# Gate's block of w_in ahead of the gates' products, gelu and tanh in pairs, pool's copies ahead of squares

### Which function is being tuned?

```python
h = rmsnorm(x, norm1_g); z = h @ w_in                 # 1024 -> 1536
zx, zg, zp = z[..., :512], z[..., 512:1024], z[..., 1024:]
xc = causal_dwconv(zx, ...)                           # 4 taps
r, i = sigmoid(xc @ wa + ba), sigmoid(xc @ wx + bx)   # 8 heads of 64
a = exp(-8 * r * softplus(-lam))
hl = linear recurrence over time: h = a*h + sqrt(1 - a*a) * (i * xc)
lru_out  = hl * gelu(zg)
pool_out = (causal means of zp over 2, 4, 8, 16 - zp) @ pool_w * pool_scale
x = x + concat(lru_out, pool_out) @ w_out
u = causal_dwconv(rmsnorm(x, norm2_g) @ ffn_up, ...)  # 3 taps, 1024 -> 6144
x = x + (gelu(u[..., :3072]) * u[..., 3072:]) @ ffn_down
y = rmsnorm(x, final_g)
```

### What was edited?

In segments 1 to 4 TensorE does gate's block of w_in before the gates' products, and the banks are numbered so. ScalarE copies pool's results out before the later norm squares, and then takes gelu 0 and 1, tanh of gates 0 and 1, gelu 2 and 3, tanh of gates 2 and 3, where it took eight tanh and then four gelu. On VectorE the norm of a left tile goes from the middle of the recurrence to behind the gated inputs (`f1`), and in segment 4 the last norm goes behind the first taps of ffn_up.

```diff
         number_zp(k, P_ORD)
         number_pool(k)
+        number_zg(k, range(4))
         number_gates(k)
-        number_zg(k, range(4))
...
                     for c in P_ORD:
                         pool_mm(k, c)
-                    gates_mm(k)
                     for i in range(8, 12):
                         w_in_mm(k, i)
+                    gates_mm(k)
                     w_out_mm(k - 1, o[0])
...
-                def gates(k):
+                def gates(k, cs):
...
-                    for c in range(4):
+                    for c in cs:
...
+                    for c in P_ORD:
+                        pool_out(k, c)
                     for j in n1[2:]:
                         n1_sq(j)
-                    for c in P_ORD:
-                        pool_out(k, c)
-                    gates(k)
-                    for c in range(4):
-                        gz_out(k, c)
+                    for cs in ((0, 1), (2, 3)):
+                        for c in cs:
+                            gz_out(k, c)
+                        gates(k, cs)
                     decay(k)
...
                         recurrence(k - 1, (0, 1))
+                        recurrence(k - 1, (2, 3))
+                        f1(k)
                         for j in left[1:]:
                             n2_xn(j)
-                        recurrence(k - 1, (2, 3))
-                        f1(k)
...
-                        if k == NSEG - 1 or len(o) == 4:
+                        if len(o) == 4:
                             n2_xn(o[2])
-                        if len(o) == 4:
                             x1_add(o[3])
...
                 up_taps(0, 1)
+                n2_xn(O_OF[NSEG - 2][-1])
                 up_taps(1, 1)
```

More of the change, by code:

```diff
@@ L1081, in _ @@
                         gz_out(k, 3)
-                        gates(k)
+                        gates(k, range(4))
                         n1_out(n1[2])
```

### What does the profiler show before the change?

One profiled execution on the slowest core, in us unless ns is written; L12 is line 12 of the kernel. 1 busy time (PEld: TensorE's weight loads), 2 busy tenths in 40 slices (PEclk: granted clock), 3 DMA queues, 4 the chain that ended last, 5 costly groups with the idle time before them and its releaser, 6 DMA issues.

```text
span 784.0 us, 11477 instructions; the slowest of 8 cores (776.4 to 784.0 us)
## 1 busy us (share of the span) xinstructions
PE 721.4 (92%) x3690; PEld 361.0 (46%) x3690; DVE 504.4 (64%) x780; ACT 370.9 (47%) x617; POOL 272.8 (35%) x296
## 2 busy tenths in 40 slices
PE   1688796988889999999999999999999999999995
PEld 1235342444444455555555555555555444444442
DVE  2445969587879878788788788788786042222222
ACT  4259684868474555555555555555553021110111
POOL 6046335252525445245344344344346010000000
PEclk9979999899999999999999999999999999999998
DMA  9979369462996425362352142142136743333321
GB/s 193 146 219 199 75 165 212 95 161 68 203 228 172 144 32 76 55 81 26 57 81 32 24 54 29 27 54 29 27 54 132 153 151 118 108 108 108 107 82 54
DMA packets 77212, 81.14 MB, mean 103 GB/s; under 512 B 31712, under 2 KB 61792, under 8 KB 77152
## 3 DMA queue, kind: packets, MB, share of 16 engines
q1 hardware_dynamic: 41424, 55.99, 25.7%
q0 software_dynamic: 35728, 24.42, 23.4%
HBM read 78.66 MB, written 19.32 MB: 125 GB/s over the span
## 4 chain that ended last, share of the span: by engine, by line
PE 76%; DMA 8%; DVE 5%; issue 3%; ACT 3%; POOL 2%; SPq 1%; DVEq 0%; POOLq 0%; ACTq 0%
PE ps L873 33%; PE ps L929 22%; PE ps L867 11%; PE ps L802 5%; PE ps L851 4%; DMA sb_arena<-w_in 4%; DMA x1s<-sb_arena 2%; ACT sb_arena L950 2%; DVE sb_arena L1238 2%; POOL sb_arena L616 1%; ACT L950 1%; DMA sb_H<-sb_arena 1%; DMA sb_xa<-xp 1%; DMA sb_vecs<-vecs 1%; SPq L462 1%
## 5 line engine op out<-in xcount | busy, mean ns | idle before, releaser
L1325 DVE SCALAR_TENSOR_TENSOR sb_arena<-ps,sb_vecs,sb_arena 128x832 f32<-128x832 f32 (+4 forms) x384 | 284.5, 772 | 63.8 <-ACT sb_arena L950 53.8
L873 PE MATMUL ps<-sb_H,sb_xa 128*128 128x418 bf16 (+1 forms) x1536 | 274.6, 339 | 0.4 <-issue 0.4
L950 ACT ACTIVATE sb_arena<-ps,sb_vecs 128x832 f32<-128x832 f32 (+6 forms) x184 | 162.4, 892 | 167.6 <-PE ps L873 135.7
L873 PEld LDWEIGHTS ps<-sb_H,sb_xa 128*128 128x128 bf16 x1536 | 150.2, 98 | 122.9 <-issue 0.8
L641 POOL TENSOR_TENSOR sb_arena<-sb_arena 128x832 bf16<-128x832 f32 (+1 forms) x72 | 125.4, 1742 | 191.7 <-ACT sb_arena L950 156.5
L950 ACT ACTIVATE sb_arena<-sb_arena 128x832 f32<-128x832 f32 (+5 forms) x126 | 102.8, 831 | 179.5 <-DVE sb_arena L1380 157.2
L802 PE MATMUL ps<-sb_H,sb_arena 128*128 128x448 bf16 (+4 forms) x480 | 99.6, 371 | 11.9 <-ACT sb_arena L950 6.6
L562 POOL TENSOR_SCALAR sb_stats<-sb_stats 128x1 f32<-128x1 f32 x51 | 15.5, 304 | 228.3 <-ACT sb_arena L950 227.0
L867 PE MATMUL ps<-sb_H,sb_xa 128*128 128x512 bf16 x384 | 86.6, 379 | 0.0
L1380 DVE TENSOR_TENSOR sb_arena<-ps,sb_arena 128x1024 f32<-128x1024 f32 x17 | 20.8, 1224 | 92.6 <-PE ps L929 92.6
L929 PE MATMUL ps<-sb_arena 128*128 128x512 bf16 x340 | 78.9, 379 | 0.0
(11 more groups left out here) (84 smaller groups left out, 512.4 us busy)
## 6 DMA issues: line engine op xcount, KB each, us to landing
sb_xa<-ffn_up POOLq DMA_DIRECT2D x24, 512.0 KB, 9.7
x1s<-sb_arena SPq DMA_DIRECT2D x17, 512.0 KB, 5.5
sb_arena<-x1s SPq DMA_DIRECT2D x17, 512.0 KB, 4.4
y<-sb_arena SPq DMA_DIRECT2D x17, 512.0 KB, 2.9
sb_xa<-xp SPq DMA_DIRECT2D x16, 512.0 KB, 7.1
sb_arena<-xp SPq DMA_DIRECT2D x16, 512.0 KB, 5.0
sb_arena<-ffn_down POOLq DMA_DIRECT2D x5, 512.0 KB, 12.6
sb_arena<-w_in POOLq DMA_DIRECT2D x2, 1024.0 KB, 26.8
```

Of the source, the lines that this page charges most:

```text
L873: ins = e.matmul(bk[:, SLOT_AT + n0 * i:SLOT_AT + n0 * i + UP_N[i]], lhsT=wt[:, kc, :], rhs=H[:, kc, c0 + n0 * i:c0 + n0 * i + UP_N[i]], s ...
L950: return e.activation(out=out, in_=in_, func=func, **kw)
L1325: e.scalar_tensor_tensor(out=o_, in0=i_, scalar=vcol(V_FCW, a * 48 + ch), in1=o_, op0=ALU.mult, op1=ALU.add).then_inc(s["v_ut"], 1)
```

### How long did it take before?

| what | value |
|---|---|
| time, median of 3 | 786.97 us (785.3 to 788.13) |
| profiled execution | 785.62 us; span of the slowest core 784.0 us |
| PE busy | 721.4 us (92%) |
| DVE, ACT, POOL busy | 64%, 47%, 35% |
| chain that ended last | PE 76%, DMA 8%, DVE 5% |
| granted TensorE clock, 91.75 to 99.58 us | 0.78 |
| granted TensorE clock, 138.97 to 146.99 us | 0.75 |
| granted TensorE clock, 146.99 to 157.35 us | 1.00 |

### What happened to the run time?

The kernel now needs 1.1% more time.

The changed kernel takes 794.62 us, median of six runs (792.29 to 799.01), against 787.21 us for the kernel before in the same runs: a ratio of 1.0112, 95% interval 1.0089 to 1.0135 (the medians alone lie 0.94% apart). The predicted 783.0 us lies on the other side, and the result outside the range. In a few executions, of the kernel before as of the others, the cores of one die or both ran at a lower clock, up to 914.89 us long; the medians of the experiments count them, the ratios leave them out. The profiled execution of the changed kernel took 798.72 us, the second longest of its six; its slowest core, core 6, spans 797.2 us.

A forecast was written before the change was run, and what follows sets the result against it. TensorE in segments 1 to 4 was taken as bound by waits ahead of w_out, on ScalarE freeing PSUM banks and VectorE's recurrence. Terms: 4.4 - 1.9 + 0.2 + 1.3 = 4.0 us gained; predicted 783.0 us, range 779.5 to 787.

The forecast's parts named there:

- segment 1: the last gate tied to gelu 3, a slower clock: Segment 1, w_out: waiting also for gelu 3 and a matmul loses 0.9 us, a slower clock 1 us more; -1.9 together.
- segment 2: no wait behind the square, less late transposes: Segment 2: w_out starts 5.9 us earlier, about 1.5 us of it lost to two delayed transposes; 4.4 us left.
- segments 3 and 4: They gain the norm's 1.28 us on VectorE and give nearly all back to gelu 3; 0.2 us together.
- last stage: a norm less ahead of w_out: Last stage: a norm of 1.28 us leaves the chain ahead of w_out, gaining 1.3 us.
- The gain of 5.9 us in segment 2: With pool's copies first and gate's block in zp's long free banks, w_out starts near 141.1 instead of 146.99.
- the late transposes: Segment 2: the norm now delays two transposes that the next segment reads, losing about 1.5 us.
- The clock's term: Segment 1: TensorE idles some 5 us before w_out, and a slower clock there costs 1 us by estimate.
- the way to 790 us: Lower clock in every segment, about 2 us each, and late transposes holding next segment's first matmuls; slower at chance 0.11.

### Why was the prediction wrong?

**The main cause.** The new order moves TensorE's longest idle time from ahead of gate's block of w_in to right ahead of w_out, and w_out then runs its first microseconds at half the clock. With TensorE kept busy in that wait by repeated matmuls, and nothing else touched, the kernel took 786.8 us instead of 794.62, and the kernel before took 786.55 beside it; w_out itself came down by 4.92 us, from 53.71 to 48.79 in the mean of the cores, where it had 48.33 before the change. Of the 9.06 us that the mean core lost, w_out has 5.38; the repeats brought 2.6 more in segment 2, where GpSimd and VectorE no longer got in each other's way (last section). The granted clock of w_out went from 1.00 to 0.85, 0.89 and 0.88 in three segments of the slowest core with the change, and back to 1.00 with the repeats; four matmuls of 512 columns take 1.91 us at the low level and 1.03 at the high one. The Trainium skill says of it (TensorE: Matmul & The Clock Gate, Part 1): "the default state is throttled, and activity releases the throttle." The trace agrees: w_out is slow where only two matmuls stand between it and 4.60 us without one, and at the full rate after 4.32 us of repeats.

**Where the forecast went wrong.** The prediction added up a gain by parts. Beside it, what the mean of the cores gained in each part, from the profiled execution of either kernel (us; a minus is a loss):

| part | forecast | measured |
|---|---|---|
| segment 1: the last gate tied to gelu 3, a slower clock | -1.9 | -2.3 |
| segment 2: no wait behind the square, less late transposes | 4.4 | -1.3 |
| segments 3 and 4 | 0.2 | -4.5 |
| last stage: a norm less ahead of w_out | 1.3 | -1.0 |
| sum | 4.0 | -9.1 |

Two steps failed above all: the gain in segment 2, and the clock, which was charged in segment 1 alone.

**Why the idle time cost less before.** It lay ahead of gate's block, and the low clock fell on that block: in segment 1 on seven of eight cores (granted clock 0.67 to 0.82), in segment 2 on three (0.70 to 0.77), in segment 3 on two. But w_out had to wait for the recurrence on VectorE as well, and by the time the block was done TensorE had the full clock again. In segment 1 of core 4 the block ended at 99.65 and the last products that w_out reads at 99.43, so a fast block would have gained next to nothing. In segment 3 the block ran at the full clock, and w_out still waited 0.76 us for the products, 1.05 in segment 4. PE, kernel before, core 4:

```profile
91.75 7.90 PE L802 MATMUL ps<-sb_H,sb_arena 128*128 128x448 bf16 x32 [1.60 <-ACT sb_arena L950]
...
177.80 6.21 PE L802 MATMUL ps<-sb_H,sb_arena 128*128 128x448 bf16 x32 [2.19 <-ACT sb_arena L950]
184.78 1.02 PE L851 MATMUL ps<-sb_arena,sb_H 128*128 128x512 bf16 x4 [0.76 <-DVE sb_H L1250]
...
222.65 1.02 PE L851 MATMUL ps<-sb_arena,sb_H 128*128 128x512 bf16 x4 [1.05 <-DVE sb_H L1250]
```

Not all was hidden: in segment 2 of the same core the block took 8.18 us and ended 6 us after the products, so that the 2 us by which it was slower than segment 3's 6.21 put off w_out in full. From the starts and ends of block, products and w_out on every core, the low clock cost the kernel before about 1.5 us over the four segments, by estimate. Now that block comes first at the full clock, TensorE runs dry, and the loss falls on w_out, which hides behind nothing.

**The gain of 5.9 us in segment 2 was read from one core.** Before late transposes were taken off, 5.9 us were to come from a gate that waited 4.56 us for pool's copies, held behind a square. That wait stood on the slowest core of one execution; on three others the same gate waited 2.43, 1.38 and 1.16 us, and four show no such wait. Nor did the copies' place do away with it: with pool's copies moved alone the gates' waits went, but gate's block behind them waited up to 5.9 us instead, and the kernel took 786.12 us, no different from before. From pool's last matmul to w_out the eight cores took 8.9 to 16.7 us before, mean 11.83, and after the change 10.94 in the mean: 0.9 us gained of the 5.9. And pool's matmuls ended 1.3 us later after the change, as the adds for pool's sums kept GpSimd busy for 8.09 us in the mean instead of 6.88 (last section); from the segment's first matmul to w_out it is 31.06 us where it was 30.65. For the late transposes 1.5 us were charged; w_out up to the next segment's first matmul is 0.9 us longer.

**Segment 1 was right in kind.** The forecast was a loss of 0.9 us for the tie of the last gate to gelu 3 and of 1 us for a slower clock in w_out. Measured, mean of the cores: 0.74 us later from pool's end to w_out, and w_out 1.85 us longer (15.82 for 13.97). The clock's term was too small by nearly half.

**The clock was charged once, and it fell three times.** For segments 3 and 4 together a gain of 0.2 us was forecast, with w_out at the full clock. Their last gates wait 2.97 and 1.86 us on the slowest core, and in the mean w_out took 15.34 us for 13.76 and 11.32 for 10.30: 2.6 us for the clock alone. That the clock might fall in every segment was named, as the way to 790 us; it fell in segments 1, 3 and 4, while in segment 2, after 2.10 us of idle time, seven of eight cores kept the full clock. The other 1.9 us are in segment 4, whose w_out started 26.76 us after the segment's first matmul instead of 24.83; 1.4 of them are there with the repeats too, so the clock is not the cause of these; what it is stays open.

**The gain of 1.3 us in the last stage became a loss.** Taking segment 4's last norm out of the chain ahead of w_out does start that w_out 1.18 us earlier. But on six of the eight cores VectorE, not TensorE, sets the pace from there to the third pair's ffn_up block, which waits 2.1 to 2.2 us for it; on two it waits for a transpose. The norm is still in its chain, and in its new place it took 1.95 us instead of 1.28. The chain on VectorE and the matmul that waits for it, changed kernel, core 6:

```profile
254.84 4.46 DVE L1325 SCALAR_TENSOR_TENSOR sb_arena<-ps,sb_vecs,sb_arena 128x832 f32<-128x832 f32 x4
259.21 1.95 DVE L1170 SCALAR_TENSOR_TENSOR sb_arena<-sb_arena,sb_stats 128x1024 bf16<-128x1024 f32 x1
261.08 4.44 DVE L1325 SCALAR_TENSOR_TENSOR sb_arena<-ps,sb_vecs,sb_arena 128x832 f32<-128x832 f32 x4
```

```profile
286.04 6.15 PE L873 MATMUL ps<-sb_H,sb_xa 128*128 128x418 bf16 x34 [2.15 <-DVE sb_arena L1345]
```

With the orders undone and VectorE's moves left in, the stretch from ffn_up to the end was 552.48 us; with the copies moved alone, so that the moves are the only difference, it was 550.97. The moves cost 1.5 us there, and give back 2.5 in the segments, which reach w_out in 111.53 us instead of 114.06: with the moves in and the orders undone the whole kernel took 786.23 us, no difference from before that can be measured.

**What stays open.** With the orders changed and VectorE's moves undone the kernel took 791.31 us, so the moves cost another 3.3 us beside the new order, though nothing without it. For the mean core it is 0.8 us (788.8 for 788.0 over all executions); the rest is in the slowest cores, which stand further apart. On the slowest core a transpose of 9.52 us and a wait of 7.12 us for GpSimd in segment 4 go with it; two cores of eight show such a wait, where the longest of its kind in the kernel before is 5.0 us on one core; why it comes only with both was not tried. Nor were TensorE's new order and ScalarE's undone one by one.

### What carries over to other kernels?

An idle stretch of TensorE has two prices, its length and the slow matmuls after it; before moving work across a wait, ask which block will stand behind it, and let that be one which another engine's chain hides anyway. Where a wait can't be had away, a few repeated matmuls in it can keep the clock: here the kernel took 786.8 us with them instead of 794.62, 4.9 us of it in the blocks right behind the waits. And a wait that carries the forecast is to be looked up on every core before it is booked: the 4.56 us here were one core's.

### What did the runs show of the hardware?

The adds on GpSimd that make pool's sums take about 0.95 us each beside VectorE's taps, which read one operand from PSUM. With VectorE's cast and the recurrence behind it, which work in SBUF alone, they get in each other's way, and which of the two is held up depends on which comes first. Where the cast begins between two adds, the next add takes three times as long. The changed kernel, core 6, segment 2: the six adds, one of them by itself, and VectorE's cast and recurrence beside it:

```profile
127.23 9.14 POOL L616 TENSOR_TENSOR sb_arena<-sb_arena 128x462 f32<-128x462 bf16 x6 [3.81 <-ACT sb_arena L950]
...
131.60 3.09 POOL L616 TENSOR_TENSOR sb_arena<-sb_arena 128x452 bf16<-128x452 f32 x1
...
131.53 1.29 DVE L1207 CAST sb_arena<-sb_arena 128x448 bf16<-128x448 f32 x4
132.74 1.16 DVE L1221 SCALAR_TENSOR_TENSOR sb_arena<-sb_arena 128x448 f32<-128x448 f32 x2
133.81 1.83 DVE L1239 TENSOR_TENSOR_SCAN sb_arena<-sb_arena 128x448 f32<-128x448 f32 x1
```

Where an add is well under way as the cast begins, the adds keep their 0.94 us and the cast is the one that is longer. The kernel before, core 4, where the six adds took 6.39 us with the gaps between them, and the four casts 2.14 instead of 1.29:

```profile
122.43 6.39 POOL L616 TENSOR_TENSOR sb_arena<-sb_arena 128x462 f32<-128x462 bf16 x6 [3.02 <-ACT sb_arena L950]
...
127.53 2.14 DVE L1206 CAST sb_arena<-sb_arena 128x448 bf16<-128x448 f32 x4
```

In segments 1 to 3 of all six kernels, on every core, it is one or the other: beside an add of 2.9 us or more the four casts took 1.28 or 1.29 us. The Trainium skill (GPSIMD Engine Reference, Key points) has GpSimd share its SBUF interfaces with VectorE, with contention where VectorE works in a 2-port mode or reads two SBUF inputs. The trace fits: 0.95 us beside the taps, 3.09 beside the cast and the recurrence. So a quarter of a microsecond decides: on core 5 of the changed kernel the cast came 13.45 us after segment 2's first matmul instead of core 6's 13.22, an add was still running, and the six adds kept GpSimd busy for 5.67 us instead of 8.44. It differs from core to core: in the kernel before these six adds kept GpSimd busy between 5.7 and 8.5 us, the slow case on four cores of eight, and after the change on seven. With TensorE kept busy in its wait it was on none: the cast came 15.2 us or more after the segment's first matmul, when the adds were done or nearly so.
